# Reloading the residual stream from the SyncE queue, at an earlier point, instead of from the ScalarE queue

**Profiler page.** How to read it: one execution, slowest core, us unless ns; L and a number is a source line. 1 busy time by engine, 2 the same in 40 slices (tenths; PEclk the granted TensorE clock), 3 DMA queues, 4 the chain that set the end, 5 groups by cost and what they waited for, 6 DMA issues and landing times.

```text
span 2589.3 us, 48899 instructions
## 1 busy us (share of the span) xinstructions
PE 2453.0 (95%) x18685; PEld 2360.7 (91%) x18685; DVE 1137.4 (44%) x2054; ACT 782.3 (30%) x1606; POOL 1336.4 (52%) x1111
## 2 busy tenths in 40 slices
PE   4999999999999999799988999889799999999998
PEld 4999999999999998688876899779799999999997
DVE  7433333321262475566764552553733333332113
ACT  6433344300030312644435320232444434420002
POOL 4777777654454443133334744005577777765451
PEclk8999999999999999899998999999899999999999
DMA  4232223684132111000113512352222333376411
GB/s 176 91 106 98 98 98 105 219 268 146 48 116 66 38 42 58 1 4 14 45 40 108 187 46 101 114 197 72 82 99 99 105 105 108 104 248 220 147 46 75
DMA packets 276719, 268.00 MB, mean 104 GB/s; under 512 B 13832, under 2 KB 254050, under 8 KB 275435
## 3 DMA queue, kind: packets, MB, share of 16 engines
q1 hardware_dynamic: 225962, 148.56, 19.1%
q10 hardware_dynamic: 50144, 117.55, 12.1%
q0 software_dynamic: 480, 0.05, 0.0%
HBM read 196.04 MB, written 70.07 MB: 103 GB/s over the span
## 4 chain that ended last, share of the span: by engine, by line
PE 86%; DVE 8%; issue 3%; ACT 2%; DMA 2%; SPq 0%; POOL 0%; ACTq 0%; DVEq 0%; POOLq 0%
PE bank L456 14%; PE bank L458 14%; PE bank L457 14%; PE bank L816 8%; PE bank L814 8%; PE bank L817 8%; PE bank L827 3%; PE bank L826 3%; PE bank L828 3%; PE bank L1622 1%; PE bank L1606 1%; DVE s_junk L2611 1%; PE bank L1638 1%; PE bank L1642 1%; DMA xa<-x_park 1%
## 5 line engine op out<-in xcount | busy, mean ns | idle before, releaser
L426 POOL TENSOR_TENSOR w_hi<-raw,cst 128x512 fp32r<-128x512 f32 (+2 forms) x222 | 241.7, 1089 | 632.0 <-PE bank L458 485.9
L456 PE MATMUL bank<-chunk_hi,w_lo 128*128 128x344 f32 x1056 | 338.3, 320 | 1.8 <-DVE xa L1063 1.8
L457 PE MATMUL bank<-chunk_lo,w_hi 128*128 128x344 f32 x1056 | 337.5, 320 | 0.0
L458 PE MATMUL bank<-chunk_hi,w_hi 128*128 128x344 f32 x1056 | 337.2, 319 | 0.0
L739 POOL TENSOR_TENSOR slot_lo<-wA,slot_hi 128x512 fp32r<-128x512 f32 x176 | 227.8, 1309 | 154.8 <-ACT slot_hi L734 154.8
L739 POOL TENSOR_TENSOR slot_lo<-wS,slot_hi 128x512 fp32r<-128x512 f32 x176 | 229.0, 1301 | 133.3 <-ACT slot_hi L734 133.3
L431 POOL TENSOR_TENSOR w_lo<-raw,w_hi 128x512 fp32r<-128x512 f32 (+2 forms) x242 | 275.5, 1139 | 42.7 <-ACT w_hi L423 25.1
L456 PE MATMUL bank<-h_hi,w_lo 128*128 128x344 f32 (+1 forms) x744 | 239.7, 322 | 0.0
L458 PE MATMUL bank<-h_hi,w_hi 128*128 128x344 f32 (+1 forms) x744 | 237.6, 319 | 0.0
L457 PE MATMUL bank<-h_lo,w_hi 128*128 128x344 f32 (+1 forms) x744 | 237.4, 319 | 0.0
L826 PE MATMUL bank<-bt_hi,slot_lo 128*128 128x280 f32 x704 | 205.6, 292 | 0.0
(11 more groups left out here) (418 smaller groups left out, 6221.4 us busy)
## 6 DMA issues: line engine op xcount, KB each, us to landing
hid<-hh ACTq DMA_DIRECT2D x44, 516.0 KB, 2.7
hid<-hl ACTq DMA_DIRECT2D x44, 516.0 KB, 3.5
wA<-in_ffn_gate SPq DMA_DIRECT2D x88, 256.0 KB, 2.9
wA<-in_ffn_up SPq DMA_DIRECT2D x88, 256.0 KB, 3.0
chunk_hi<-hid ACTq DMA_DIRECT2D x18, 1032.0 KB, 11.5
chunk_lo<-hid ACTq DMA_DIRECT2D x18, 1032.0 KB, 14.9
raw<-in_ffn_down SPq DMA_DIRECT2D x48, 256.0 KB, 2.8
raw<-in_w_in SPq DMA_DIRECT2D x44, 256.0 KB, 2.9
```

The lines of the kernel that those rows point to most:

```text
L426: nc.gpsimd.tensor_tensor(w_hi[part], raw[part], cst[:, C_ONE:C_ONE + 1, 0:ph["width"]].to_broadcast([P, nk, ph["width"]]), ALU.mult)\
L456: nc.tensor.matmul(out, b, hi, start=first, stop=False)
L457: nc.tensor.matmul(out, a, lo, start=False, stop=False)
L458: m = nc.tensor.matmul(out, a, hi, start=False, stop=last)
```

**Starting point.**

- median of 3 runs: 2589.57 us (2587.55 to 2591.2)
- the profiled execution: 2591.2 us, span in the trace 2589.3 us
- PE busy: 2453.0 us (95%)
- PEld busy: 2360.7 us (91%)
- POOL / DVE / ACT busy: 1336.4 / 1137.4 / 782.3 us
- chain that ended last: PE 86%, DVE 8%, issue 3%, ACT 2%, DMA 2%
- mean granted TensorE clock: 0.979 of full

**Task.**

```python
def swiglu(x, w_gate, w_up, w_down):
    return ((jax.nn.silu(x @ w_gate) * (x @ w_up)) @ w_down).astype(x.dtype)

def decoder_layer(x, ...):
    x = x + 0.5 * swiglu(rms_norm(x, ln_ffn1), ffn1_gate, ffn1_up, ffn1_down)
    y, new_state, new_shift, va = token_mix(rms_norm(x, ln_mix), ...)
    x = x + y
    x = x + cross_attn(rms_norm(x, ln_xattn), mem_k, mem_v, xa_q, xa_o)
    x = x + 0.5 * swiglu(rms_norm(x, ln_ffn2), ffn2_gate, ffn2_up, ffn2_down)
    return x, new_state, new_shift, va
```

**Change tried.** The three DMAs that load the stream back are issued by SP and no longer by ACT. ACT issued them in its program for the last of the 22 steps, behind its copy of the bank in which P7 ended. SP issues them behind its loads of the first hidden chunk and ahead of its loads of the down weights, once the last P2 (n = 1) or the last P7 (n = 2) is done.

```diff
@@ def ffn_loads(sp, n):
             sp.wait_ge(S("t_raw"), 6 * n)
             chunk_load(sp, n, 0)
             last = (0, c0 + FT - 1)
+            sp.wait_ge(S("f_pe"), pe_n(last, "P2" if n == 1 else "P7"))
+            for t in range(3):
+                sp.dma_start((x, xa)[n - 1][:, :, tslice(t)], x_park[n][:, :, tslice(t)]).then_inc(S("x_in2"), 16)
             sp.wait_ge(S("f_pe"), pe_n(last, "ta"))
@@ def ffn_scalar(act, n), period(c):
                 silu(c, 2)
                 snap_shot(c, 2)
-                if not more:
-                    for t in range(3):
-                        act.dma_start((x, xa)[n - 1][:, :, tslice(t)], x_park[n][:, :, tslice(t)])\
-                            .then_inc(S("x_in2"), 16)
                 if more:
                     operand_high(act, n, "A12", nxt)
```

**After the run.** Run time went up by 0.89%.

The changed kernel took 2612.93 us (median of 4 runs, 2607.68 to 2618.11) against 2590.01 us for the kernel before (4 runs, the three of the table above and one more): 22.9 us more, a ratio of 1.0089 with a 95% interval of 1.0068 to 1.0108. The runs of the changed kernel lie up to 10 us apart; the profiled one took 2610.2 us, with a span of 2608.3 us, which is 19.0 us longer than the 2589.3 us of before.

A forecast was written before the change was run, and what follows sets the result against it. PE was taken as the limit: n = 2 stall 6.2, less 1.8 of saved wait, plus 2 for the clock and 1 for the n = 1 stall gave +7.4 us, so 2597 us, range 2590 to 2604 us.

The forecast's parts named there:

- That PE is the limit here and an earlier reload can save only 1.8 us: Start of the down products: PE waits for the reloaded stream only once, 1.76 us for n = 2, saving about 1.8 us.
- That the small weight loads queue behind the reload: SP queue: delivering in order, it makes the down weights wait behind the 4128 KB reload, which lands 11.2 us after issue.
- The size of that stall for n = 2: Start of the n = 2 down products: PE starts at about 2319.5 and not 2313.34, a stall of 6.2 us.
- The size of the stall for n = 1: Start of the n = 1 down products: PE stalls 0 to 2 us, entered as 1 us in the sum.
- The clock: PE after the stall: idle stretches of several us lower the granted clock, for which 2 us were added.
- The way to the other side: DMA engines let small weight loads through beside the reload: no stall, 1.8 us saved, 2587.8 us; within 0.2% had chance 0.27.

**Why the prediction missed.**

The changed kernel is slower because the down weights stand behind the reload of 4128 KB in the SP queue, and PE, which sets the pace, has nothing to multiply until they land: it stalls once in each SwiGLU block, 6.18 us in the first (n = 1) and 12.59 us in the second (n = 2). The prediction had this mechanism and its direction, and put the stalls at half of that and less, 6.2 and 0 to 2 us.

**That PE is the limit here and an earlier reload can save only 1.8 us: right.** Before the change PE waited once for the stream, 1.76 us for n = 2. After it this wait is gone, and nothing more was won.

**That the small weight loads queue behind the reload: right, and it is the main cause of the result.** With the reload of n = 2 alone moved to the SP queue, released by the same product as before, the kernel took 13.1 us more and PE stalled 12.1 us for the down weights. With the reload left in the ACT queue and the weights merely asked for as late as the reload, it took 2593.24 us against 2590.78 (ratio 1.0009, 0.9999 to 1.0018), and PE did not stall for weights. A half tile of 128 KB landed in 2.2 to 7.5 us beside the reload and in 11.4 to 14.6 us behind it. The Trainium skill says in DMA: Bandwidth & Descriptors, section Queues, rings and completion order, that SP and ACT each own one ring on each of the same 16 DMA engines, that descriptors are consumed in ring order within one, and that an engine goes round between rings packet by packet. These runs agree on the order, with 2.2 to 7.5 us in the other queue and 11.4 to 14.6 us in the same; that the turn goes by the packet no run here shows.

**The size of that stall for n = 2: the step that failed.** It was put at 6.2 us and measured 12.59 us. The sum took 11.2 us for the reload, from one other transfer of the same 4128 KB, and let the weights land 11.7 us after its issue; they landed after 18.1 us. That row was of a store, made as a single DMA of whole rows. The reload is three loads in pieces of 1376 bytes, and the trace before the change has its own landing times for n = 2:

```profile
DMA to landing us min/median/max: 7.7/11.8/17.4
```

The third of these DMAs was issued at 2307.7, so the stream was back 18.8 us after the first issue at 2306.32. The timeline of before says the same: DVE, which waited for it, began to add at 2325.12. Other loads ran beside it there, but it is the nearer price. With the reload cut into whole rows, queue and bytes the same, the weights landed after 13.1 us and the stall was 7.54 us, so the shape accounts for 5.0 us of the error of 6.4. About 2 us of these are rate and a slower start (421 against 378 GB/s), and the rest is likely that a slower reload shares more of its time with ACT's last store and its loads of the next chunk, issued 10.7 us behind it. How these two divide was not isolated, and the other 1.4 us of the error stay without a cause.

**The size of the stall for n = 1: the same step.** It was put at 0 to 2 us and measured 6.18 us. The reload was expected to land 11 to 14 us after its issue, the longer time for the stores of hidden activations beside it, with the weights right behind; they came after 18.9 us. In whole rows it was 16.8 us and the stall 4.05 us. Issuing the reload 7 us earlier than before did not make up for this.

**The clock: right in kind, a little small.** 2 us were added for a lower granted clock after the idle time. The granted clock fell to 0.50 in each of the two stalls, and 11 matmuls after each started 0.29 us apart instead of 0.16, 1.4 us each, 2.8 us together.

With what was measured the sum is 12.6 + 6.2 + 2.8 - 1.8 = 19.8 us, against 19.0 us between the two profiled executions. The medians differ by 22.9 us; the other 4 us lie within the spread of the runs of the changed kernel (2607.68 to 2618.11), of which one has a trace, so where they come from stays open.

**The way to the other side, that the engines let the weights through beside the reload and nothing stalls: did not happen,** as both were in one queue. It does happen when the two stand in different queues, as the 2.2 to 7.5 us show.

**What to carry to other kernels.**

Before a bulk transfer is moved to another queue, look for the small loads that PE will want next in that queue: their time to land becomes the rest of the bulk transfer plus their own, and a queue that is "free" because its engine is idle may be the one that feeds the weights. Price a transfer by its own landing times in the trace, the longest one where everything behind it waits, and not by another transfer with the same bytes but another shape, direction or time. An earlier start of a transfer is worth no more than the wait for it that the profile shows on the engine that sets the end, here 1.76 us.

**What the runs showed of the hardware.**

The order of a queue holds for whatever stands behind a bulk transfer. With the first four half tiles of the down weights issued ahead of the reload, in the same queue, PE started in time, and stalled 5.25 us (n = 1) and 2.87 us (n = 2) for the fifth, which landed 15.6 and 14.6 us after its issue.

The reload in pieces of 1376 bytes moved at 378 GB/s and in whole rows of 4128 bytes or more at 421 GB/s, both from DRAM to SBUF and while no other transfer ran. The Trainium skill gives in DMA: Bandwidth & Descriptors, section Specifications, 512 bytes as the least transfer for line rate; the trace shows a gain of 11% well above that size, and here the measurement decides.

A stall of 6.18 us and one of 12.59 us cost PE the same at the restart: 11 matmuls at a granted clock of 0.50, the 1.2 GHz level, about 1.4 us each time.
